# Two stream tiles on the way at a time, for tiles 36 to 60, in a decoder block on eight cores

## The diff under test

Before tile n is asked for, n from 36 to 60, SyncE also waits until tile n - 2 has landed. Where tiles n - 2 and n - 1 are two guests that share a semaphore, it waits for tile n - 3 instead. `landed` is the wait that TensorE already used ahead of a tile, moved to a function.

```diff
+PACED = range(36, 61)
...
+        def landed(n):
+            if n in GUESTS:
+                return sem(GUEST_SEM[n]), 16 * list(GUEST_SEM.values()).count(GUEST_SEM[n])
+            return sem(f"slot{TURN[n] % NSLOT}_in"), 16 * (TURN[n] // NSLOT + 1)
...
+                if n in PACED:
+                    sp.wait_ge(*landed(n - 3 if n - 1 in GUESTS and GUEST_SEM.get(n - 2) == GUEST_SEM[n - 1] else n - 2))
                 if n == 0:
                     sp.dma_start(slot(n)[:, 512:], stream[n][:, 512:]).then_inc(sem("slot0_in"), 16)
...
             def arrived(n):
-                if n in GUESTS:
-                    pe.wait_ge(sem(GUEST_SEM[n]), 16 * list(GUEST_SEM.values()).count(GUEST_SEM[n]))
-                else:
-                    pe.wait_ge(sem(f"slot{TURN[n] % NSLOT}_in"), 16 * (TURN[n] // NSLOT + 1))
+                pe.wait_ge(*landed(n))
                 return slot(n)
```

## What the kernel has to compute

```python
h = rms_norm(x, norm_mix)
proj = h @ w_in
ya = gated_delta(...) @ w_branch_a
yb = nsa_attention(...) @ w_branch_b
x = x + (sigmoid(gate_a) * ya + sigmoid(gate_b) * yb) @ w_out
# peer_ffn, for each token and each of 8 heads
s1, i1 = lax.top_k(sc[:, :, 0], 16); s2, i2 = lax.top_k(sc[:, :, 1], 16)
top, sel = lax.top_k(cand, 16)
u, v = expert_u[eidx], expert_v[eidx]
x = x + einsum('thk,thkd->td', softmax(top) * gelu(u . h), v)
out = rms_norm(x, norm_final)
```

## Baseline

| what | value |
|---|---|
| time, median of 3 (lowest to highest) | 270.65 us (267.49 to 278.81) |
| the profiled execution's own time | 267.31 us |
| its span on the slowest core | 265.5 us (all cores 258.5 to 265.5) |
| busy share: PE, PEld, DVE, ACT, POOL | 70%, 43%, 53%, 24%, 26% |
| moved by DMA | 78.70 MB, mean 296 GB/s |
| chain that ended last | PE 51%, DMA 28%, DVE 7%, issue 7%, ACT 4% |
| tile 49 issued (a guest) | 92.92 us |
| tiles 59 and 60 issued (guests) | 106.16 us |
| last ring tile ahead of tile 64 issued by | 110.2 us |
| tile 64 issued (a guest, behind `own_done`) | 124.40 us |
| wait of SyncE for slots, tiles 21 and on | 60.8 us in 34 waits |
| granted TensorE clock, mean of a core | 0.788 to 0.809 |

### Profiler output for the unedited kernel

The page is one execution under the profiler, slowest core; times in us unless marked ns, Lnnn a source line. Parts: engine busy times, 40 slices in busy tenths (PEclk is TensorE's granted clock), DMA queues, the critical chain, the costliest instruction groups (busy, mean ns, idle before and its releaser), DMA issues.

```text
span 265.5 us, 5425 instructions; the slowest of 8 cores (258.5 to 265.5 us)
## 1 busy us (share of the span) xinstructions
PE 185.6 (70%) x2229; PEld 113.6 (43%) x2229; DVE 139.5 (53%) x429; ACT 63.0 (24%) x160; POOL 69.7 (26%) x86
## 2 busy tenths in 40 slices
PE   7899999999998999699999873510463334333342
PEld 5598786677665668497565431100010000000001
DVE  0629981696645325213521198498875444444562
ACT  3424195010031011321751523120210000000003
POOL 4110163134003002700000047340384544243000
PEclk9999999999999999979999978755555555555555
DMA  6999999999999589992899929999999999999960
GB/s 114 339 335 338 341 350 283 273 354 331 338 337 307 185 225 314 311 343 83 255 333 331 336 80 320 296 332 348 339 342 338 352 338 336 354 346 331 352 278 20
DMA packets 18184, 78.70 MB, mean 296 GB/s; under 512 B 2205, under 2 KB 2741, under 8 KB 14192
## 3 DMA queue, kind: packets, MB, share of 16 engines
q1 hardware_dynamic: 12768, 43.65, 50.3%
q0 software_dynamic: 5152, 34.57, 38.6%
q10 hardware_dynamic: 240, 0.14, 0.3%
HBM read 78.22 MB, written 0.14 MB: 295 GB/s over the span
## 4 chain that ended last, share of the span: by engine, by line
PE 51%; DMA 28%; DVE 7%; issue 7%; ACT 4%; SPq 1%; POOL 1%; POOLq 0%; DVEq 0%; ACTq 0%
PE ps L368 50%; DMA ring<-in_experts,choice 26%; DMA shared<-in_x 3%; DVE vb L1427 2%; PE ps L517 1%; POOL ring L1638 1%; ACT TTf L903 1%; DVE La L1493 1%; ACT L1039 0%; ACT choice L1102 0%; SPq L318 0%; DVE shared L1133 0%; DVE shared L1135 0%; ACT sqk L1025 0%; ACT shared L903 0%
## 5 line engine op out<-in xcount | busy, mean ns | idle before, releaser
L368 PE MATMUL ps<-ring,La 128*32 128x256 f32 x256 | 34.1, 625 | 59.9 <-DVE La L1493 59.9
L1638 POOL DMA_INDIRECT ring<-in_experts,choice x31 | 38.7, 1248 | 87.0 <-DVE choice L1452 44.0
L1509 DVE CUSTOM_DVE_ANT_0 TTf<-ring,TTf 128x1024 f32<-128x1024 f32 x32 | 39.1, 1223 | 27.4 <-DMA ring<-in_experts,choice 27.3
L368 PE MATMUL ps<-shared,ring 128*128 128x256 f32 x192 | 48.3, 393 | 0.5 <-ACT shared L903 0.5
L368 PEld LDWEIGHTS ps<-ring,La 128*32 128x32 f32 x256 | 6.4, 138 | 87.4 <-DVE La L1493 87.4
L368 PEld LDWEIGHTS ps<-shared,ring 128*128 128x128 f32 x192 | 34.4, 190 | 6.3 <-ACT shared L903 0.9
L368 PE MATMUL ps<-ring,shared 128*32 128x256 f32 (+3 forms) x344 | 28.8, 342 | 2.3 <-issue 2.3
L1102 ACT ACTIVATE choice<-choice 128x1 f32<-128x1 f32 x32 | 6.5, 203 | 73.7 <-DVE choice L1509 73.7
L368 PEld LDWEIGHTS ps<-ring,shared 128*32 128x32 f32 (+2 forms) x344 | 13.6, 119 | 6.0 <-issue 2.9
L1493 DVE SCALAR_TENSOR_TENSOR La<-cst,choice 128x32 f32<-128x32 f32 x32 | 8.1, 252 | 9.3 <-ACT choice L1102 9.3
L368 PE MATMUL ps<-ring,kbg 128*32 128x256 f32 x160 | 11.4, 422 | 1.9 <-ACT TTf L903 1.7
(11 more groups left out here) (340 smaller groups left out, 264.3 us busy)
## 6 DMA issues: line engine op xcount, KB each, us to landing
ring<-in_stream SPq DMA_DIRECT2D x72, 512.0 KB, 12.6
lent<-in_stream SPq DMA_DIRECT2D x4, 512.0 KB, 9.9
shared<-in_stream SPq DMA_DIRECT2D x3, 512.0 KB, 9.9
shared<-in_x SPq DMA_DIRECT2D x4, 256.0 KB, 6.5
ring<-in_experts,choice POOLq DMA_INDIRECT x33, 19.7
ring<-in_stream SPq DMA_DIRECT2D x2, 256.0 KB, 6.0
rowc<-in_rowp POOLq DMA_DIRECT2D x1, 448.0 KB, 9.7
cst<-in_consts SPq DMA_DIRECT2D x1, 380.0 KB, 8.7
```

The costliest lines, as they stand in the source:

```text
L368: return pe.matmul(o, lhsT, rhs, start=start, stop=stop, skip_group_check=True)
L1509: dve.tensor_tensor_reduce(prod, gslot[n % GSLOTS][:, 0:D], hrow, 1.0, 0.0, ALU.mult, ALU.add, dots[:, n:n + 1]).then_inc(sem("dots_done"), 1)
L1638: pool.indirect_dma_start(gslot[n % GSLOTS], None, experts, bass.IndirectOffsetOnAxis(ap=eidx[:, n:n + 1], axis=0))\
```

## Timing with the edit

The edit cost 2.6% of the run time.

The changed kernel took 274.94 us (median of 10 runs), the kernel before 267.43 us in as many runs on the same chip: a ratio of 1.0257, with a 95% interval of 1.0213 to 1.0301. By this ratio it is slower by 2.6%, about 6.9 us (the two medians are 7.5 us apart). The profiled execution's spans went from 258.5 to 265.5 us on the eight cores to 265.1 to 273.1 us; the same 78.70 MB were moved, at a mean of 288 GB/s instead of 296. (This rate is the bytes over the span, so it says no more than the span does.)

What follows compares the result with a forecast made beforehand. The prediction took TensorE's own sequence to bound the kernel from about 62 to 118 us, and the gathers the end. 270.65 us less 1.0 for the pauses, with 0 cost on the chain, gave 269.5 us (265 to 274.5, 8 in 10).

Steps and rivals of the forecast that it cites:

- The rate of a pair of tiles: Paced stream tiles: 4.0 us from issue to landing, so at best one per 2.0 us; tile 60 asked for about 117 us.
- its way to a slower kernel: Paced tiles at 2.5 us each delay the first gather by 5 us, to 275.5 us; over 2% slower: chance 0.07.
- That is still early, so the cost on the chain is 0: Tile 64 and those behind come 0 to 2 us later, before the first gather; cost to TensorE's chain 0.
- The slack: The stream ran nearly empty from 120 to 125 us (68 GB/s) and dry again from 150 to 155 us.
- What sets the end: From the first gather, put at 159.49 us, the gathers set the kernel's end.
- The pauses: TensorE's two gaps of "issue", 1.73 and 2.08 us, may be waits for code behind weights; 1 us of 3.8 counted back.
- The argument that the pause at 85 us had little ahead of it: Tiles then landed 4.7 us after issue, with little ahead of them; reason for counting only 1 us of 3.8.
- The starting time: The forecast subtracted 1.0 us from 270.65 us for the kernel before.

## Review

### Why the prediction was wrong

Main cause of the measured outcome: with two tiles on the way, the weights arrive at 208 to 236 GB/s from 70 to 130 us instead of 266 to 299, since a tile takes 4.9 us from issue to landing and two of them make one tile per 2.45 us. From about 135 us to some 8 us before the end the DMA engines have no idle stretch (on all eight cores a busy share of 0.99 or more from 135 to 160 us), so the bytes put off lengthen the kernel. In the kernel before, a core had moved 45.6 to 48.0 MB by 160 us, in the changed one 43.0 to 45.8 MB, and over 40 core profiles each missing MB goes with 2.8 us. With three on the way in place of two, all else the same, the kernel took 265.07 us, faster than the one before (268.28 us beside it, ratio 0.986, interval 0.977 to 0.995).

- **The rate of a pair of tiles** (2.0 us per tile, from the quickest landing of 4.0 us, tile 60 asked for at 117 us): this step failed, and the other misses follow from it. The quickest landing of the unlimited queue was taken for the usual one of a pair. The median was 4.9 us on the slowest core (4.7 to 5.2 on the others), so 2.45 us a tile. Tiles 59 and 60 were asked for at 122 to 128 us. The prediction had 2.5 us per tile in hand as its way to a slower kernel, at 275.5 us and with a chance of 0.07; in size that is what came, 274.94 us. The way there was only in part the one it named, a later first gather: on the slowest core it came 3.5 us later (158.07 for 154.56 us), and in the mean of the eight cores 1.8 us.
- **"That is still early, so the cost on the chain is 0"**: this step failed at the rate that came, and would have held at the predicted one. With three on the way a tile came per 2.0 to 2.3 us, and TensorE waited for no tile. With two, each paced tile was indeed early for its own use: the output projection waited for none. But SyncE asks in order, and the tiles of the search stand behind the paced ones. Tile 64 was asked for at 132 us, 14 us after its semaphore was raised. On the slowest core TensorE waited 14.3 us for tiles of the search between 130 and 180 us.
- **The slack** was seen (68 GB/s from 120 to 125 us, 202 from 150 to 155) but not counted in bytes, and read on one core: over the eight cores the first stretch had 68 to 338 GB/s. On core 0 the pacing put off 3.9 MB and the idle stretches took in 1.7 MB of it. With only tiles 36 to 48 paced, or only 49 to 60, the kernel took 266.08 and 267.98 us, against 268.28 us for the kernel before: the slack holds either half, and not both.
- **What sets the end**: the prediction started from the first gather, at 159.49 us. That was the fourth one; the first was issued at 154.56 us on that core. More important, its start sets nothing by itself: pacing the early tiles alone brought it to 148 to 150 us, and the time stayed within half a per cent.
- **The pauses** (1 us of 3.8 us expected back): they did shrink, and the size was too small on TensorE's side. That they wait for code is not shown. Every pause closed, 2.24 us in the mean of the cores, and `own_done` came 3.8 us earlier in the mean (117.6 for 121.4 us), more than the pauses themselves. On the slowest core before, the granted clock was 0.80 from 110 to 115 us, right behind the pause of 2.08 us, so part of the rest may lie there; it was not told apart. The argument that the pause at 85 us had little ahead of it was no good sign: it closed too.
- **The starting time**: the sum started from 270.65 us, the median of three runs; over ten runs the kernel before took 267.43 us. So a change of -1 us was forecast and one of +6.9 us came, which is 8 us apart, where 269.5 and 274.94 us are 5.4.

On the fixed part of a transfer, the Trainium skill ("DMA: Bandwidth & Descriptors", "Anatomy of one DMA — SWDGE (gpsimd) path") gives about 2.0 us besides the bytes, for a transfer that GpSimd issues. An estimate by that page for one 512 KB tile is 2.0 + 0.524/0.436 = 3.2 us. The tiles here are issued by SyncE; the quickest tile of a pair took 3.3 to 4.0 us on the eight cores, near the estimate, and the median was 4.7 to 5.2 us, well above it. On the pauses, the Trainium skill ("Runtime: NRT & Kernel Launch", "Instruction fetch mechanics") says that each sequencer fetches its code through a DMA queue of its own, in blocks of 16 KiB, and that this is mostly hidden. The profile shows 17 packets of 0.28 MB in all on one instruction queue, which agrees with the size, and 7 of 0.06 MB on another. That it is hidden agrees with two and three tiles on the way, and not with the unlimited queue, where 2.24 us a core showed, if the pauses are such fetches.

What stays open: no run shows what a pause waits for. Nor is it told why the late pause stayed closed on seven cores when only tiles 36 to 48 were limited. Nor was it tried whether the gain with three on the way, 1.4% in few runs, grows if the tiles ahead of 36 are paced too.

### What to carry to other kernels

Before limiting the transfers on the way, divide the usual time to landing by the depth: 4.9 us by 2 gave 214 GB/s where the engines can move 335. One more tile on the way cured it. In a kernel whose last part is bound by transfers, count the slack in bytes moved by a fixed time, not in how early each tile is: an in-order queue hands every delay on to all that stand behind. And a limit on the queue may be worth having all the same, since TensorE's idle time that ends with "issue" shrank at each step from no limit to two. In time, three and four on the way (0.986 and 0.991 of the kernel before) can't be told apart.

### What was not expected of the hardware

- TensorE's pauses with no releaser depended on another engine's queue: 0.00, 0.04, 0.90 and 2.24 us a core with two, three, four and unlimited tiles on the way. With only tiles 36 to 48 limited the late pause stayed closed as well, on seven cores, so the number on the way at the moment does not decide it alone.
- The median time to landing of the ring tiles asked for from 72 to 127 us grew with the depth: 4.7 to 5.2, 6.5 to 6.9, 6.9 to 7.3 and 8.8 to 9.8 us on the eight cores, with two, three, four and unlimited tiles on the way.
- When TensorE was starved, from 140 us on (2.07 us busy of 5), its granted clock was at half, the lower of its two levels (1.2 of 2.4 GHz), from 145 to 160 us; before, on its slowest core, it was at full speed from 145 to 150 us. The products of the output projection and the query tiles took 519 ns in the mean instead of 422. It cost nothing that can be told apart: the DMA engines were busy throughout that stretch, and a core's mean granted clock added next to nothing to what its megabytes by 160 us tell of its span.
